# Transposes of the norm rows and of the SSD output: from TensorE to transposing DMAs in SyncE's queue

## The chip, the cores and the metric

The kernel runs on 8 cores of one Trainium2 chip. Each core does the same program on its own share of the batch and exchanges nothing with the others. The time is device microseconds of the slowest core, as the median of the runs: 3831.37 us over 3 runs (3823.96 to 4220.23).

Engine names: PE is TensorE (PEld its weight load), DVE is VectorE, ACT is ScalarE, POOL is GpSimd, SP is SyncE, which here only issues DMAs (SPq is its queue).

## The reference

One layer of a hybrid encoder, for two prompt streams of 4096 tokens and four sample streams of 16 tokens on each core, width 1024:

```
h    = rms_norm(x, norm_mix_w) * (1 + sc1) + sh1
u, z, xbc, dt = split(h @ w_in)
ya   = pool_mixer(u);   yb = ssd_mixer(z, xbc, dt)      # yb ends in a gated group norm
x    = x + g1 * (concat(ya, yb) @ w_out)
h    = rms_norm(x, norm_ffn_w) * (1 + sc2) + sh2
x    = x + g2 * (square(relu(h @ w_ff1 + b1)) @ w_ff2 + b2)
y    = rms_norm(x, final_norm_w)
```

`sh`, `sc` and `g` come from a conditioning vector per stream. `rms_norm` works along the channels of a token. The matrix products need the channels on the partitions.

## The kernel before

**Tiling.** A core has 17 tiles: 16 of 512 prompt tokens (four blocks of 128) and one with the 64 sample tokens. Weights in bf16 come from device memory as slabs of 1 MB into a ring of four buffers; a tile takes 27 slabs (4 of `w_out`, 7 of `w_in`, 8 of `w_ff1`, 8 of `w_ff2`). `ring_load(s)` in SyncE's program waits until PE is through with slab s - 4, then issues the load.

**Order of the work.** Each engine has one program, written out in order. One round of PE is: `outproj` of tile i (128 matmuls), `proj` of tile i+1 (a small `dt_mm`, then seven runs of 32 matmuls, one slab each, in four PSUM banks that ACT empties), and then 64 slots. Each slot has one group of eight matmuls of the feed-forward part of tile i (`ff1` in slots 0 to 31, `ff2` in 32 to 63) and a piece of the SSD scan of tile i+1 (`ssd_slot`; block b begins at slot 5 + 14 b).

**Norm rows.** `stats1` and `square2` on ACT get the sums of squares, `scale1`/`scale2` on DVE write the normalised rows, token on the partition, into `nbuf` (bf16, four blocks). In `norm_tr` PE turns them: 32 transposes of 128x128 into PSUM banks 4 to 7 (L438). `norm_evac` copies them to `h1` (part of the buffer `G1`) or `h2`, multiplied by the norm weight and with the shift added: PSUM groups 0 and 2 on ACT (4 instructions of 128x512, L740), 1 and 3 on DVE (4 instructions, L1045). For tile i+1 `norm1` stands in `outproj(i)` before its last 32 matmuls; `scale1` and `norm_evac` stand on DVE between `out_evac` 0 to 3 and 4 to 7. For tile i `norm2` stands in `proj(i+1)` ahead of its fifth run (`N2_POS`), and its DVE part in `proj` between `pool_windows(1)` and `taps(8)`. The conditioned weight differs by stream, so the sample tile takes 4 instructions of 16 tokens for each of the 8 channel groups.

**SSD output.** `ssd_yn` on DVE writes the normalised output of block b into `ynb` at slot 14 of the block (the next block's slot 0). `ssd_yt` turns it on PE (8 transposes, L643), four slots later, and `ssd_cat` on ACT copies it into `catT`, from which `outproj` reads it.

**Around it.** `nbuf` is shared: blocks 0 to 3 are also `xdt`, `xdtd`, `xD` and `ynb` of the SSD. `stats1` of the next tile waits until the last block of `ynb` has been read. In `proj`, ACT's first `x_evac` waits for POOL's last `add_x2`, which follows `out_evac` 7. DVE's `taps` feed ACT's `x_silu`, and ACT's later PSUM evacuations stand behind those.

Of the kernel before, what the change touches and what calls it, by code (L numbers as in the profile page):

```python
# [15 lines left out]
NT = 17  # L16
# [85 lines left out]
def build_program():  # L102
# [140 lines left out]
    def hst(t, b):  # L243
# [46 lines left out]
    ac_ysq, ac_yln, ac_yrs, dv_yn, pe_yt, ac_cat = (  # L290
        ev("ac_ysq", 4), ev("ac_yln", 4), ev("ac_yrs", 4), ev("dv_yn", 4), ev("pe_yt", 4), ev("ac_cat", 4))
# [73 lines left out]
    def tensor_program(e):  # L365
# [65 lines left out]
        def norm_tr(t, sc, done):  # L431
            for p in range(4):
                pt = bank(4 + p).bitcast(BF16)
                for k2 in range(2):
                    for b in range(t.nb):
                        w.wait_ge(*sc.at(t.i, b))
                        kc = 2 * p + k2
                        ins = e.transpose(out=pt[:, k2 * 512 + b * 128:k2 * 512 + b * 128 + t.bs],  # L438
                                          in_=nbuf[0:t.bs, b, kc * 128:(kc + 1) * 128],
                                          identity=ident_b[0:t.bs, 0:t.bs])  # L440
                ins.then_inc(done.sem, 1)

        def norm1(t):
            if t.i == 0:
                w.wait_ge(*dv_ada.at(7))
            else:
                w.wait_ge(*ac_cat.at(t.i - 1, 3))
                w.wait_ge(*dv_ht.at(t.i - 1, 3))
            norm_tr(t, dv_sc1, pe_n1)

        def norm2(t):
            if t.i + 1 < NT:
                w.wait_ge(*dv_dtr.at(t.i + 1))
                w.wait_ge(*ac_eall.at(t.i + 1))
            else:
                w.wait_ge(*ac_cat.at(t.i, 3))
                w.wait_ge(*dv_ht.at(t.i, 3))
            norm_tr(t, dv_sc2, pe_n2)

        def outproj(t):  # L460
            i = t.i
            for n2 in range(2):
                for kq in range(2):
# [10 lines left out]
                    for b in range(t.nb):  # L474
# [20 lines left out]
                        if t.p and t.og(n2, kq, b) == 11 and i + 1 < NT:  # L495
                            norm1(tiles[i + 1])
# [49 lines left out]
        def ssd_in(t, b):  # L546
# [13 lines left out]
            if b == 0 and i > 0:  # L560
                w.wait_ge(*dv_h2.at(i - 1, 0))
            elif b == 0:
                w.wait_ge(*ac_eall.at(0))
# [14 lines left out]
        def ssd_seg(t, b, k):  # L578
# [6 lines left out]
            elif k == 0 and i > 0:  # L585
                w.wait_ge(*dv_h2.at(i - 1, 1))
# [80 lines left out]
        def ff1(t, m):  # L667
# [36 lines left out]
        norm1(tiles[0])  # L704
# [4 lines left out]
        for t in tiles:  # L709
# [11 lines left out]
            else:  # L721
                norm2(t)
# [6 lines left out]
    def scalar_program(e):  # L729
# [62 lines left out]
        def stats1(t):  # L792
# [3 lines left out]
            else:  # L796
                w.wait_ge(*pe_yt.at(i - 1, 3))
# [7 lines left out]
        def square2(t, b):  # L805
            i = t.i
            if i + 1 < NT:
                w.wait_ge(*pe_n1.at(i + 1, 3))
            else:
                w.wait_ge(*pe_yt.at(i, 3))  # L810
# [15 lines left out]

        def norm_evac(t, h, wm, part, p, done, out):
            i = t.i
# [1094 lines left out]
```

## Time and profile before

| | |
|---|---|
| median of 3 runs | 3831.37 us |
| profiled execution | 3822.38 us |
| its span, slowest core | 3819.3 us |
| PE, DVE busy | 94%, 65% |
| ACT, POOL busy | 44%, 45% |
| granted TensorE clock, mean | 0.971 |
| DMA queue of SyncE | 48.2% of 16 engines |

The span runs from the first to the last instruction of the core. A line such as L369 is a line of the kernel; all matmuls share L369, and nearly all ACT work shares L740, so work is told apart by the buffers it writes and reads (`sb_h` is `h2`, `sb_G` holds `h1` and the feed-forward activations). In a timeline a row merges several instructions of one kind; the number in brackets is the engine's idle time before it and the instruction that ended it.

### The profile page before, as it was taken

How to read it: one execution, taken by the hardware profiler on the slowest of the kernel's cores; microseconds unless marked ns; L12 is line 12 of the kernel's file. 1: busy time of each engine (PE TensorE's matmuls, PEld its weight loads, DVE VectorE, ACT ScalarE, POOL GpSimd, SP SyncE). 2: the span in 40 equal slices, each digit the busy share in tenths (PEclk: the TensorE clock that was granted, in tenths of full speed). 3: DMA queues.
4: the chain of work that ended last, by engine and by line, in shares of the span. 5: the costliest groups of instructions: out<-in, count | busy, mean ns of one | idle time of the engine just before them, and what ended most of it. 6: DMA issues, size and time to landing. Idle time of an engine off the chain costs nothing.

```text
span 3819.3 us, 57631 instructions; the slowest of 8 cores (3798.8 to 3819.3 us)
## 1 busy us (share of the span) xinstructions
PE 3573.6 (94%) x19582; PEld 1691.9 (44%) x19582; DVE 2490.0 (65%) x2639; ACT 1676.5 (44%) x3170; POOL 1718.0 (45%) x1070
## 2 busy tenths in 40 slices
PE   6899999999999999999999999999999999999895
PEld 2334444444444444444444444444444444444442
DVE  2636658495776758495776859585776759585452
ACT  3424345363635445362545445353635445353422
POOL 0213535445463635444372635445363635444332
PEclk8987999999999999999999999999999999999898
DMA  9998744444344544455454545444454544444557
GB/s 244 211 241 206 166 166 166 165 145 177 142 167 156 175 165 170 162 114 181 170 186 162 176 157 176 155 153 163 148 177 155 177 157 175 155 123 172 179 173 258
DMA packets 111304, 655.25 MB, mean 172 GB/s; under 512 B 17998, under 2 KB 18638, under 8 KB 47648
## 3 DMA queue, kind: packets, MB, share of 16 engines
q1 hardware_dynamic: 109100, 627.42, 48.2%
q0 software_dynamic: 1920, 24.15, 4.6%
q8 instruction: 165, 2.70, 0.3%
q14 instruction: 119, 0.97, 0.1%
HBM read 626.60 MB, written 65.85 MB: 181 GB/s over the span
## 4 chain that ended last, share of the span: by engine, by line
PE 70%; DVE 12%; DMA 7%; issue 6%; ACT 4%; SPq 1%; POOL 0%; DVEq 0%; ACTq 0%; POOLq 0%
PE ps L369 68%; DVE sb_nbuf L1044 4%; DMA sb_ring<-wff_b 2%; DMA sb_G<-w_ada_r 2%; DVE sb_SM L1040 2%; DVE sb_G L1040 2%; DVE sb_xres L1048 1%; DVE sb_tst L1048 1%; ACT sb_G L740 1%; ACT sb_h L740 1%; PE ps L438 1%; DMA rows_s<-sb_rows 1%; PE ps L558 1%; PE ps L643 1%; DMA nconv_p<-sb_xlast 1%
## 5 line engine op out<-in xcount | busy, mean ns | idle before, releaser
L369 PE MATMUL ps<-sb_ring,sb_G 128*128 128x512 bf16 (+2 forms) x5248 | 1191.4, 380 | 16.8 <-DMA sb_ring<-wff_b 8.8
L369 PE MATMUL ps<-sb_h,sb_ring 128*128 128x512 bf16 (+1 forms) x4352 | 948.8, 373 | 30.4 <-DMA sb_ring<-wff_b 25.4
L369 PEld LDWEIGHTS ps<-sb_ring,sb_G 128*128 128x128 bf16 (+2 forms) x5248 | 505.9, 98 | 617.9 <-issue 44.6
L1434 POOL TENSOR_TENSOR sb_xres<-sb_xres,sb_tst 128x512 f32<-128x512 f32 x260 | 339.5, 1309 | 724.8 <-DVE sb_tst L1040 724.5
L369 PE MATMUL ps<-sb_G,sb_ring 128*128 128x512 bf16 (+1 forms) x2720 | 596.1, 380 | 59.3 <-ACT sb_G L740 42.6
L369 PEld LDWEIGHTS ps<-sb_h,sb_ring 128*128 128x128 bf16 x4352 | 410.0, 100 | 505.1 <-issue 49.6
L740 ACT ACTIVATE sb_G<-ps,sb_vecs 128x512 bf16<-128x512 f32 (+1 forms) x544 | 360.6, 664 | 568.8 <-PE ps L369 565.0
L1434 POOL TENSOR_TENSOR sb_xres<-sb_xres,sb_rows 128x1024 f32<-128x1024 f32 (+1 forms) x130 | 341.4, 2647 | 305.1 <-DVE sb_nbuf L1044 261.0
L1434 POOL TENSOR_TENSOR sb_G<-sb_G 128x512 bf16<-128x512 bf16 (+1 forms) x272 | 342.6, 1267 | 295.7 <-ACT sb_G L740 295.6
L369 PE MATMUL ps<-sb_ring,sb_catT 128*128 128x512 bf16 (+1 forms) x2080 | 463.5, 384 | 4.7 <-DMA sb_ring<-wout_b 4.7
L1040 DVE TENSOR_TENSOR sb_tst<-ps,sb_rows 128x512 f32<-128x512 f32 x260 | 179.2, 689 | 390.3 <-PE ps L369 384.8
L369 PEld LDWEIGHTS ps<-sb_G,sb_ring 128*128 128x128 bf16 x2720 | 261.2, 101 | 373.4 <-issue 113.8
L1048 DVE SCALAR_TENSOR_TENSOR sb_tst<-sb_G,sb_vecs,sb_tst 128x512 f32<-128x512 bf16 (+1 forms) x612 | 393.1, 716 | 5.9 <-ACT sb_tst L740 5.7
L1040 DVE TENSOR_TENSOR sb_G<-sb_G 128x512 bf16<-128x512 bf16 (+1 forms) x272 | 269.3, 994 | 165.2 <-ACT sb_G L740 164.4
L1434 POOL TENSOR_TENSOR sb_SM<-sb_mask_le,sb_a_t 128x1024 bf16<-128x1024 f32 (+1 forms) x136 | 277.5, 2059 | 216.1 <-DVE sb_catT L1048 192.8
L369 PEld LDWEIGHTS ps<-sb_ring,sb_catT 128*128 128x128 bf16 (+1 forms) x2080 | 205.2, 99 | 252.4 <-issue 27.1
L740 ACT ACTIVATE sb_G<-ps 128x512 bf16<-128x512 f32 (+1 forms) x340 | 198.5, 584 | 171.0 <-PE ps L369 155.4
L740 ACT ACTIVATE sb_nbuf<-sb_ytm 128x512 bf16<-128x512 f32 (+1 forms) x136 | 84.1, 620 | 409.1 <-DVE sb_ytm L1040 409.1
L1040 DVE TENSOR_TENSOR sb_SM<-sb_SM,sb_CBm 128x1024 bf16<-128x1024 bf16 (+1 forms) x136 | 194.6, 1434 | 41.4 <-ACT sb_SM L740 41.0
L1434 POOL TENSOR_TENSOR sb_nbuf<-sb_nbuf,sb_eall 128x1024 bf16<-128x1024 bf16 (+1 forms) x68 | 151.6, 2229 | 155.0 <-DVE sb_nbuf L1040 155.0
L740 ACT ACTIVATE sb_SM<-ps 128x512 bf16<-128x512 f32 (+1 forms) x264 | 148.7, 585 | 151.3 <-PE ps L369 151.1
L740 ACT ACTIVATE sb_XC<-sb_tst 128x512 bf16<-128x512 f32 (+1 forms) x204 | 124.0, 608 | 194.6 <-DVE sb_tst L1048 194.4
(129 smaller groups left out, 3650.7 us busy)
## 6 DMA issues: line engine op xcount, KB each, us to landing
sb_ring<-wff_b SPq DMA_DIRECT2D x272, 1024.0 KB, 4.9
sb_ring<-win_b SPq DMA_DIRECT2D x112, 1024.0 KB, 4.9
sb_ring<-wout_b SPq DMA_DIRECT2D x64, 1024.0 KB, 5.0
sb_xres<-xp SPq DMA_DIRECT2D x64, 512.0 KB, 8.3
y_p<-sb_xres SPq DMA_DIRECT2D x64, 512.0 KB, 8.9
sb_G<-xp SPq DMA_DIRECT2D x60, 512.0 KB, 7.5
sb_G<-w_ada_r SPq DMA_DIRECT2D x16, 1024.0 KB, 23.5
wff_b<-w_ff_r POOLq DMA_DIRECT2D x16, 1024.0 KB, 16.7
```

The lines of the kernel that those rows point to most:

```text
L369: return e.matmul(out, lhsT=lhsT, rhs=rhs, start=(k == 0), stop=(k == n - 1))
L438: ins = e.transpose(out=pt[:, k2 * 512 + b * 128:k2 * 512 + b * 128 + t.bs], in_=nbuf[0:t.bs, b, kc * 128:(kc + 1) * 128], identity=ident_ ...
L558: ins = e.transpose(out=pt[0:Q, kc * 128:(kc + 1) * 128], in_=XC[:, kc, c0:c1], identity=ident_b[:, :])
L643: ins = e.transpose(out=pt[:, kc * Q:(kc + 1) * Q], in_=ynb[0:Q, kc * 128:(kc + 1) * 128], identity=ident_b[0:Q, 0:Q])
L740: return e.activation(out=out, in_=in_, func=func, **kw)
L1040: return e.tensor_tensor(out=out, in0=in0, in1=in1, op=op)
L1044: return e.tensor_scalar(out=out, in0=in0, scalar1=s1, scalar2=None, op0=op0)
L1048: return e.scalar_tensor_tensor(out=out, in0=in0, scalar=scalar, in1=in1, op0=op0, op1=op1)
L1434: return e.tensor_tensor(out=out, in0=in0, in1=in1, op=op)
```

## The change

PE's `norm_tr` and `ssd_yt` are taken out, with ACT's `h1_evac`, `norm_evac` and `ssd_cat` and the waits on the PSUM banks that they used. SyncE issues `dma_start_transpose` from `nbuf` straight into `h1` and `h2`, four for each norm of a prompt tile, and from `ynb` into `catT`, four for each tile. Each moves 128 rows of 1024 bf16 values (256 KB). DVE's `norm_scale` then applies weight and shift in place in SBUF, 8 instructions of 128x512 for a prompt tile. `dt_mm` no longer waits for transposes, `stats1` and `ssd_rms` wait for the DMA to have read `ynb`.

In SyncE's program the DMAs stand between ring loads, and each waits for its block on DVE:

```diff
+        def norm1_tr(t):
+            for b in range(t.nb):
+                w.wait_ge(*dv_sc1.at(t.i, b))
+                if t.i == 0:
+                    w.wait_ge(*pe_ada.at(7))
+                e.dma_start_transpose(out=h1[:, :, b * 128:b * 128 + t.bs], in_=nbuf[0:t.bs, b, :]).then_inc(d_n1, 16)
+
+        def norm2_tr(t):
+            for b in range(t.nb):
+                w.wait_ge(*dv_sc2.at(t.i, b))
+                e.dma_start_transpose(out=h2[:, :, b * 128:b * 128 + t.bs], in_=nbuf[0:t.bs, b, :]).then_inc(d_n2, 16)
+
+        def y_tr(t, b):
+            w.wait_ge(*dv_yn.at(t.i, b))
+            e.dma_start_transpose(out=catT[:, 8:16, b * t.Q:(b + 1) * t.Q], in_=ynb[0:t.Q, :]).then_inc(d_cat, 16)
...
+        norm1_tr(tiles[0])
         for r in range(3):
             win_out(r)
...
             if not t.p:
+                norm2_tr(t)
                 for b in range(4):
                     state_out(t, b)
                 for s in range(S_F1[i], S_F2[i] + 8):
                     ring_load(s)
                 continue
-            for s in range(4):
+            for s in range(2):
+                ring_load(S_P[i + 1] + s)
+            norm1_tr(n)
+            for s in range(2, 4):
                 ring_load(S_P[i + 1] + s)
...
-            for s in range(4, 7):
+            for s in range(4, 6):
                 ring_load(S_P[i + 1] + s)
+            norm2_tr(t)
+            ring_load(S_P[i + 1] + 6)
             for s in range(7):
                 ring_load(S_F1[i] + s)
...
             ring_load(S_F1[i] + 7)
             ring_load(S_F2[i])
+            y_tr(n, 0)
...
-            for s in range(1, 8):
+            for s in range(1, 4):
                 ring_load(S_F2[i] + s)
-            for s in range(4):
+            y_tr(n, 1)
+            for s in range(4, 8):
+                ring_load(S_F2[i] + s)
+            y_tr(n, 2)
+            for s in range(3):
                 ring_load(S_O[i + 1] + s)
+            y_tr(n, 3)
+            ring_load(S_O[i + 1] + 3)
```

On DVE:

```diff
-        def norm_evac(t, h, wm, part, done, out):
-            i = t.i
+        def norm_scale(t, h, wm, part, out):
             w.wait_ge(dv_wm.sem, 2 + 2 * part)
-            for p in (1, 3):
-                w.wait_ge(*done.at(i, p))
-                pt = bank(4 + p).bitcast(BF16)
-                for k2 in range(2):
-                    kc = 2 * p + k2
-                    for s, a, z in halves(t):
-                        si = seq_of(t, s)
-                        ins = ts(h[:, kc, a:z], pt[:, k2 * 512 + a:k2 * 512 + z], wm[:, kc, si:si + 1], ALU.mult,
-                                 mod[:, part * 16 + kc, si:si + 1], ALU.add)
-                ins.then_inc(out.sem, 1)
+            w.wait_ge(*(n2_done(t) if part else n1_done(t)))
+            for kc in range(8):
+                for s, a, z in halves(t):
+                    si = seq_of(t, s)
+                    ins = ts(h[:, kc, a:z], h[:, kc, a:z], wm[:, kc, si:si + 1], ALU.mult,
+                             mod[:, part * 16 + kc, si:si + 1], ALU.add)
+            ins.then_inc(out.sem, 1)
```

On PE, `proj` waits for the scaled rows, and the transposes are gone:

```diff
-        norm1(tiles[0])
...
         def proj(t):
             i, T, Q = t.i, t.T, t.Q
-            w.wait_ge(*ac_h1.at(i, 1))
-            w.wait_ge(*dv_h1.at(i, 1))
+            w.wait_ge(*dv_h1.at(i))
+            if i == 0:
+                w.wait_ge(*dv_ada.at(7))
+            else:
+                w.wait_ge(*dv_y2.at(i - 1, 3))
             dt_mm(t)
...
-                    if r * 4 + j == N2_POS and i > 0:
-                        norm2(tiles[i - 1])
...
-                if b > 0 and o == 4:
-                    ssd_yt(t, b - 1)
-                if b == 3 and o == 15:
-                    ssd_yt(t, 3)
```

## Rows read from the trace of the kernel before

**Rows 1.** The page: span, busy time (share of the span) and instructions of each engine.

```profile
span 3819.3 us, 57631 instructions; the slowest of 8 cores (3798.8 to 3819.3 us)
PE 3573.6 (94%) x19582; PEld 1691.9 (44%) x19582; DVE 2490.0 (65%) x2639; ACT 1676.5 (44%) x3170; POOL 1718.0 (45%) x1070
```

**Rows 2.** The page: chain of work that ended last, share of the span by engine.

```profile
PE 70%; DVE 12%; DMA 7%; issue 6%; ACT 4%; SPq 1%; POOL 0%; DVEq 0%; ACTq 0%; POOLq 0%
```

**Rows 3.** Waits of PE: who for whom, us in total, times, longest us.

```profile
PE ps L369 <- ACT sb_G L740: 45.2, 17, 3.8
PE ps L369 <- DMA sb_ring<-wff_b: 34.2, 14, 6.4
```

**Rows 4.** Timeline of PE, tile 4's output projection: start us, us, instructions x count.

```profile
944.46 20.88 PE L369 MATMUL ps<-sb_ring,sb_catT 128*128 128x512 bf16 x96
965.18 1.95 PE L438 MATMUL ps<-sb_ident_b,sb_nbuf 128*128 128x128 bf16 x32
966.96 7.07 PE L369 MATMUL ps<-sb_ring,sb_catT 128*128 128x512 bf16 x32
973.87 0.95 PE L369 MATMUL ps<-sb_wdt,sb_G 128*128 128x16 bf16 x32
```

**Rows 5.** Timeline of all engines, same stretch; in brackets idle before and its releaser.

```profile
959.22 3.75 DVE L1044 TENSOR_SCALAR sb_nbuf<-sb_G,sb_rsd 128x1024 bf16<-128x1024 f32 x4
966.34 1.90 DVE L1045 TENSOR_SCALAR sb_G<-ps,sb_wm,sb_mod 128x512 bf16<-128x512 bf16 x4 [3.38 <-PE ps L438]
976.76 0.60 ACT L740 ACTIVATE sb_G<-ps 128x512 bf16<-128x512 f32 x1 [8.09 <-POOL sb_xres L1434]
```

**Rows 6.** Timeline of DVE, the next input projection.

```profile
991.79 6.96 DVE L1044 TENSOR_SCALAR sb_nbuf<-sb_xres,sb_rsd 128x1024 bf16<-128x1024 f32 x4 [3.58 <-ACT sb_rsd L740]
```

**Rows 7.** The same view, where PE stands still and where h2 is evacuated.

```profile
1010.04 7.03 PE L369 MATMUL ps<-sb_G,sb_ring 128*128 128x512 bf16 x24 [3.44 <-ACT sb_G L740]
1017.10 1.90 DVE L1045 TENSOR_SCALAR sb_h<-ps,sb_wm,sb_mod 128x512 bf16<-128x512 bf16 x4
```

**Rows 8.** Busy time by window: busy us of five engines, PEclk (granted clock), DMA share, GB/s.

```profile
1010.50:1013.90 3.40, 3.40 (x10) 1.20 (x9) 3.40 (x6) 1.55 (x4) 0.00 (x0) 0.50 0.00 0
1874.10:1880.90 6.80, 5.05 (x12) 1.81 (x13) 6.70 (x10) 4.45 (x9) 0.57 (x1) 0.50 0.00 0
```

**Rows 9.** Timeline of PE, one transpose group of the SSD output.

```profile
1080.23 0.61 PE L643 MATMUL ps<-sb_ident_b,sb_nbuf 128*128 128x128 bf16 x8
1080.67 3.62 PE L369 MATMUL ps<-sb_h,sb_ring 128*128 128x512 bf16 x16
```

**Rows 10.** Timelines of DVE and of SyncE's queue (SPq), the SSD stretch.

```profile
1074.84 0.87 DVE L1044 TENSOR_SCALAR sb_nbuf<-sb_ytm,sb_ssq 128x512 bf16<-128x512 f32 x2
1080.46 47.71 SPq L1635 DMA_DIRECT2D sb_ring<-wff_b  x7
```

**Rows 11.** The page: DMA issues by form, count, KB each, median us to landing.

```profile
sb_ring<-wff_b SPq DMA_DIRECT2D x272, 1024.0 KB, 4.9
y_s<-sb_xres SPq DMA_DIRECT2D x1, 256.0 KB, 2.9
npool_p<-sb_ulast SPq DMA_DIRECT2D x2, 60.0 KB, 20.6
```

**Rows 12.** Timeline of PE, the first tile's projection begins.

```profile
66.47 0.28 PE L393 MATMUL ps<-sb_ident_f,sb_fnwb 6*128 6x6 f32 x2
72.05 0.95 PE L369 MATMUL ps<-sb_wdt,sb_G 128*128 128x16 bf16 x32 [1.90 <-ACT sb_G L740]
```

**Rows 13.** Timelines of SPq and PE, the last tile.

```profile
3745.93 52.76 SPq L1635 DMA_DIRECT2D sb_ring<-wff_b  x16
3761.10 0.58 PE L438 MATMUL ps<-sb_ident_b,sb_nbuf 64*128 64x64 bf16 x8 [9.68 <-DVE sb_nbuf L1044]
3787.75 1.89 PE L369 MATMUL ps<-sb_ring,sb_G 128*64 128x512 bf16 x8 [1.71 <-DMA sb_ring<-wff_b]
3808.03 1.89 PE L369 MATMUL ps<-sb_ring,sb_G 128*64 128x512 bf16 x8 [0.68 <-DMA sb_ring<-wff_b]
```

More of the change, by code:

```diff
@@ L344, in ydone, with n1_done, n2_done, cat_done @@
         return d_xy[xslot(i, b)], xcount(i, b)
+    def n1_done(t):
+        return d_n1, 64 * t.i + 16 * t.nb
+    def n2_done(t):
+        return d_n2, 64 * t.i + 16 * t.nb
+    def cat_done(i, b):
+        return d_cat, 64 * i + 16 * (b + 1)
     def rowready(t):
@@ L494, in outproj @@
                         ins.then_inc(pe_o.sem, 1)
-                        if t.p and t.og(n2, kq, b) == 11 and i + 1 < NT:
-                            norm1(tiles[i + 1])
         def dt_mm(t):
@@ L559, in ssd_in @@
             ins.then_inc(pe_xt.sem, 1)
[L560 to L563, printed above, removed]
+            if b == 0:
+                w.wait_ge(*ac_eall.at(i))
             pt = bank(5).bitcast(BF16)
@@ L807, in square2 @@
             if i + 1 < NT:
-                w.wait_ge(*pe_n1.at(i + 1, 3))
+                w.wait_ge(*n1_done(tiles[i + 1]))
             else:
-                w.wait_ge(*pe_yt.at(i, 3))
+                w.wait_ge(*cat_done(i, 3))
             w.wait_ge(*po_x2.at(i, b))
@@ L825, in stats3 @@
             rstd(t, 8, ac_sq3, ac_ln3, ac_rs3)
-        def norm_evac(t, h, wm, part, p, done, out):
-            i = t.i
-            w.wait_ge(*done.at(i, p))
-            pt = bank(4 + p).bitcast(BF16)
-            for k2 in range(2):
-                kc = 2 * p + k2
-                for s, a, z in halves(t):
-                    si = seq_of(t, s)
-                    ins = act(h[:, kc, a:z], pt[:, k2 * 512 + a:k2 * 512 + z], AF.Identity,
-                              bias=mod[:, part * 16 + kc, si:si + 1], scale=wm[:, kc, si:si + 1])
-            ins.then_inc(out.sem, 1)
-        def h1_evac(t):
-            w.wait_ge(dv_wm.sem, 2)
-            for p in (0, 2):
-                norm_evac(t, h1, wm1, 0, p, pe_n1, ac_h1)
         def x_evac(t, m):
@@ L915, in proj @@
                 x_evac(t, m)
-                if pr is not None and m in (8, 9):
-                    w.wait_ge(dv_wm.sem, 4)
-                    norm_evac(pr, h2, wm2, 1, 2 * (m - 8), pe_n2, ac_h2)
             for m in range(4):
@@ L1006, in scalar_program @@
                 stats1(tiles[0])
-        h1_evac(tiles[0])
         proj(tiles[0])
@@ L1029, in scalar_program @@
                 rstd(t, 4, ac_sq2, ac_ln2, ac_rs2)
-                for p in (0, 2):
-                    norm_evac(t, h2, wm2, 1, p, pe_n2, ac_h2)
                 for m in range(32):
@@ L1213, in proj @@
             if pr is not None:
-                norm_evac(pr, h2, wm2, 1, pe_n2, dv_h2)
+                norm_scale(pr, h2, wm2, 1, dv_h2)
             taps(t, 8)
@@ L1350, in vector_program @@
         norm_weights(wm1, 8, V_NMW, 7)
-        norm_evac(tiles[0], h1, wm1, 0, pe_n1, dv_h1)
+        norm_scale(tiles[0], h1, wm1, 0, dv_h1)
         proj(tiles[0])
@@ L1362, in vector_program @@
                 scale1(n)
-                norm_evac(n, h1, wm1, 0, pe_n1, dv_h1)
+                norm_scale(n, h1, wm1, 0, dv_h1)
                 for j in range(4, 8):
@@ L1382, in vector_program @@
                 scale2(t)
-                norm_evac(t, h2, wm2, 1, pe_n2, dv_h2)
+                norm_scale(t, h2, wm2, 1, dv_h2)
                 for m in range(1, 32, 2):
@@ L1749, in sync_program @@
         chunk_in_a(1)
-        for kind, k in UNITS:
+        for u, (kind, k) in enumerate(UNITS):
             unit(kind, k)
+            if u in (10, 17, 24):
+                y_tr(tiles[0], (u - 10) // 7)
+        y_tr(tiles[0], 3)
         w.wait_ge(*dv_g2b.at(0))
```

89 lines of the change are left out of this document (15 added, 74 removed).

## The prediction

> **What bounds the kernel now.** I read the page first: PE is busy for 94% of the span, DVE for 65% [rows 1], and the chain of work that ended last lies 70% on PE [rows 2]. So an instruction taken off PE is worth its time, except where PE waits anyway. The waits of PE say where that is: 45.2 us behind ACT's evacuations in 17 waits, 34.2 us behind weight slabs [rows 3]. Then I read one round in the timeline, tile 3's feed-forward beside tile 4's projection and SSD. In the output projection PE runs without a gap from 944.5 to 973.9 [rows 4]. In the next projection it stands 3.44 us before 1010.04 [rows 7]: ACT's evacuations there stand behind DVE's taps, and DVE was held by the ACT statistics before 991.79 and 6.96 us of scaling [rows 6]. That stall is DVE's, once per round, and behind it the granted clock is 0.50 for 3.4 us, the lower level of 1.2 GHz [rows 8].
>
> **What comes off PE.** A norm's 32 transposes begin at 965.18, the next matmul at 966.96 [rows 4]: 1.78 us. Eight transposes of the SSD output take 0.44 us (1080.23 to 1080.67) [rows 9].
> - Norm 1 lies in the gapless stretch; for 15 full tiles after the first, 15 x 1.78 = 26.7 us saved, if `h1` is ready in time.
> - SSD output: 16 x 4 x 0.44 = 28.2 us, in stretches where PE runs through. Saved.
> - Norm 2 lies ahead of the 3.44 us stall, whose end DVE sets. PE gets there 1.8 us earlier and waits 1.8 us longer: 0. The half clock could last 6.8 instead of 3.4 us after a longer stop [rows 8], which costs 1.7 us more, up to 15 x 1.7 = 25 us; I leave that to the range, because the row after a 3.44 us stop has the shorter one.
> - ACT loses 8 evacuations and 4 copies a tile. It is 44% busy [rows 1]; its part in the stall is order, not load: 0.
>
> **What a transposing DMA costs.** No row shows one. Ends: a quarter of a 1 MB slab, which lands in 4.9 us, is 1.2 us; the other end is the 60 KB store that also consists of 1024 short runs, 20.6 us [rows 11]. A plain store of the same 256 KB lands in 2.9 us, and that is nearest by bytes and place. Four in a row overlap part of it: I take X = 2.0 us of SyncE's queue each, and 1.5 us until the last has landed.
>
> The Trainium skill speaks against this change: its page "VectorE: DVE Perf Modes", section "The three transpose paths", gives 390 ns for a 128x128 transpose on TensorE and 1309 ns for one by DMA, and advises TensorE where PSUM will do. The trace has 56 ns on PE for each of the 32 in a row, so the page's first figure is not what is saved here; the second, eight times per DMA, would be an X of about 10 us.
>
> **Is `h1` in time?** `scale1` begins at 959.22 and takes 3.75 us for four blocks [rows 5]; the first is ready at 960.2. Slab load S_P+1 goes before that, when half of the 128 matmuls are done (944.5 + 14 = 958.5), and S_P+2's buffer comes free only with the 96th, at 965.2 [rows 4], so SyncE is free. The DMAs end at 960.2 + 4X + 1.5. Then DVE scales: 8 instructions in SBUF. PSUM to bf16 takes 0.475 us (1.90 for 4) [rows 5, 7], SBUF fp32 to bf16 0.435 [rows 10]; below, nothing excludes half of it. I take 0.30, 2.4 us together; ends 1.5 and 3.8. So `h1` is ready at 964.1 + 4X; PE wants it at 973.87 - 1.78 = 972.1 [rows 4]. At X = 2.0 that is 972.1: **just in time**. Behind the waiting `norm_scale` on DVE stand `out_evac` 4 to 7, whose PSUM banks PE needs for the projection, then POOL's adds, and ACT's first evacuation waits for the last of those (before: 8.09 us idle until 976.76 [rows 5]). They follow `h1` by some 3 us plus an add, inside the first run of 32 matmuls.
>
> **The other places.**
> - Norm 2 in SyncE's queue: rows ready from 993.5 to 998.75 [rows 6], four DMAs till about 1002.5 by X = 2. Slab S_P+6 behind them is delayed some 4 us and needed after 1017: hidden. DVE wants `h2` at 1017 [rows 7]: 14 us of cover. DVE's own part goes from 1.90 to 2.4 us, and PE's waits for DVE in the first SSD block grow by 0.5 x 16 = 8 us (ends: -6 and +30).
> - SSD output: `ynb` of block 0 is ready at 1075.7, and the next slab behind it in the queue went at 1080.46 [rows 10]. `ynb` is written again a block later, 14 slots of about 2 us each, `outproj` reads `catT` at the round's end. Hidden. The last block has 1.5 us of DMA in front of the next tile's `stats1`: hidden too.
> - First tile: SyncE's queue waits for `pe_ada` 7, just after 66.47, then 4 x 2.0 + 1.5 + 2.4 gives 78.4; before, PE began at 72.05 [rows 12]: +6.4 us. Three `win_out` stores stand behind it and shift too, to about when PE can use the result.
> - Projection of the sample tile: seven short runs; S_P+6 now waits for `scale2` of tile 15: +3 us, ends 0 and 8.
> - **Last tile.** Before, the 16 slab loads began at 3745.93, in the shadow of norm 2, whose transposes run at 3761.10 [rows 13]. Now `norm2_tr` stands ahead of the state stores and of all 16. They start at 3761 + 2.0 + 3.4 (issue of four stores) = 3766.4. The loads at the end are paced 2.9 us per slab ((3808.03 - 3787.75) / 7) [rows 13]; 2 MB of stores take 5.8, then 16 x 2.9 + 1 us: the last matmuls at 3819.6 instead of 3808.0: +11.5 us.
>
> **Sum.** -26.7 - 28.2 + 8 + 6.4 + 3 + 11.5 = -26 us. Against the profiled 3822.4 (span 3819.3) that is 3796; the median of the runs shown lies 9 us higher, so 3805 us, 0.7% below 3831. A measurement of this kernel tells about 2% (77 us) from no change, so this counts as same.
>
> **Rivals.**
> 1. **`h1` comes late** (slower). Place: PE ahead of `dt_mm`. It decides from X = 2.0: beyond it each microsecond of X costs 4 per round, and the stop brings a half-clock stretch, 1.7 us. X = 3: 16 x 5.7 = +91 us, 3896. X = 4: 16 x 9.7 = +155, 3960. X = 5: 4024. For it: X is unseen, a transpose is made of 256-byte pieces instead of whole rows, and slab S_P+1, issued at 958.5, lands only at 963.4 (4.9 us [rows 11]). Against: the DMA engines are half idle. Chance 0.32; two in three of it above 3908, the rest within 2%.
> 2. **Pieces count, not bytes** (much slower). At 10 to 20 us each, `h1` is ready at 1004 to 1044, 32 to 72 us late, and SyncE's queue is held 120 to 240 us a round: +500 us and more, 4300 to 5000. The skill's 1309 ns would lead to its lower end. Against: the short runs of the 20.6 us store were of 60 bytes and queued behind slabs. Chance 0.09.
> 3. **The saving is taken back by DVE.** With 0.475 us per scaling instruction in SBUF, or POOL in its way, the first SSD block and the stall take 3 us a round: 16 x 3 = +48, 3850. Chance 0.12.
> 4. **More than the transposes is won**: the 3.44 us stop with its half clock shrinks, because ACT has 8 evacuations fewer, by 3 us a round: 3755. Nothing in the rows ties its end to those. Chance 0.04.
> The forecast keeps 0.43.
>
> **Numbers.** Faster by over 2%: 0.04. Slower: 0.09 + two thirds of 0.32 + a little of rival 3 = 0.32. Same: 0.64. The range: 3775 (sum with scaling at its low end and the first and last tile for less) up to 3980, which takes in rival 1 to X = 4.3; beyond lie rival 2 and the end of rival 1, and below it rival 4. The likeliest case alone has 3780 to 3850.
>
> **What the profile after would show.** Right: no gap on PE between the last matmul on `sb_catT` and `dt_mm`, transposing DMAs landing in 3 to 4 us, the stop on ACT's evacuations in `proj` grown from 3.4 to about 5.2 us, PE in the last tile waiting longer for slabs. Wrong: PE waiting on DVE's in-place scaling once per round, with `out_evac` 4 to 7 late behind it (rival 1); waits for `sb_ring` in every round (rival 2); growth of the DVE waits in the first SSD block (3).

## The result, and the profile after

The changed kernel is slower by 0.3%: time after over time before is 1.0032, 95% interval 1.0020 to 1.0045, so some 12 us on 3822. Some executions of either kernel are several per cent longer, at a lower granted clock on some cores, and the ratio leaves those out. The forecast was 0.7% faster. Both are changes of under 2%, but the sign is the other one, and the interval is narrow enough to say so. The profiled execution took 3827.5 us.

The page of the kernel after: span and instructions, busy time by engine, the granted clock by slice, SyncE's DMA queue (packets, MB, share of 16 engines), and the chain's share by engine.

```profile
span 3826.0 us, 54449 instructions; the slowest of 8 cores (3814.0 to 3826.0 us)
PE 3481.1 (91%) x17998; PEld 1604.0 (42%) x17998; DVE 2536.3 (66%) x2799; ACT 1510.7 (39%) x2942; POOL 1719.7 (45%) x1070
...
PEclk8988899999999999999999999999999999999896
...
q1 hardware_dynamic: 313132, 678.17, 56.3%
...
PE 62%; DVE 14%; DMA 9%; issue 7%; ACT 4%; SPq 3%; POOL 1%; DVEq 0%; ACTq 0%; POOLq 0%
```

Against [rows 1, 2]: PE is 92.5 us less busy, ACT 166 us less, and the span is 7 us longer. PE therefore idles about 99 us more. The chain of work that ended last still lies mostly on PE, with 62% where it had 70%; DVE, DMA and SyncE's queue have 2 points more each. For 198 transposing DMAs SyncE's queue has 204,000 packets more (109,100 before), about 1030 each. Where PE idles, the waits of PE say (who waits for whom, us in total, times, longest):

```profile
PE ps L378 <- ACT sb_G L693: 69.1, 15, 5.5
PE ps L378 <- DMA sb_ring<-wff_b: 51.9, 14, 25.1
PE ps L378 <- DVE sb_G L964: 45.8, 10, 27.1
PE ps L378 <- DVE sb_SM L959: 28.8, 15, 4.0
...
PE ps L378 <- ACT sb_Btm L693: 16.7, 1, 16.7
```

The first is the stop ahead of norm 2's old place, +24 us in all against [rows 3]. The next two rows hide single long waits: 25.1 us for a slab and 27.1 us for `h1` (L964 is `norm_scale`). The 16.7 us for `Btm` are one wait. Each of these long waits has its place at an end of the program.

**By stretches.** I take the start of each `outproj` as a mark (before on core 1, after on core 6, the slowest of each):

| stretch | before, us | after, us | difference |
|---|---|---|---|
| start to `outproj` of tile 0 | 272.4 | 280.6 | +8.1 |
| round 0 (to `outproj` of tile 1) | 243.0 | 266.0 | +23.1 |
| rounds 1 to 14 | 3020.4 | 2989.8 | -30.6 |
| of these, a plain one | 214.5 | 211.7 | -2.8 |
| round 15 (to `outproj` of the sample tile) | 202.1 | 199.7 | -2.4 |
| sample tile to the last matmuls | 70.1 | 78.9 | +8.8 |
| sum | 3808.0 | 3815.0 | +7.0 |

So the rounds after the first win 33 us, and the two ends lose 40. The last stretch ends where the last run of matmuls starts.

The other cores say the same. As medians over the eight cores, `outproj` of tile 1 begins at 508.3 us before and at 540.9 after (+32.6), rounds 1 to 14 take 3024.1 and 2988.1 (-36.0), and from the sample tile's `outproj` to the end PE needs 68.3 and 81.6 (+13.3). Round 0 took 225.3 to 243.0 us over the cores before and 246.4 to 273.2 after.

Rounds 1 to 14 won 30.6 us and not 14 x 2.8 = 39, because a few were not plain. Rounds 7 and 12 went from 214.0 and 214.5 us to 215.6 and 216.5. In both PE waited for `h1` (3.26 and 1.80 us), with 3.4 us of half clock behind it. Timelines of PE and of SyncE's queue, round 12:

```profile
2914.73 0.95 PE L378 MATMUL ps<-sb_wdt,sb_G 128*128 128x16 bf16 x32 [1.80 <-DVE sb_G L964]
2902.09 7.58 SPq L1542 DMA_TRANSPOSE sb_G<-sb_nbuf  x4
```

**A plain round after.** Timeline of the kernel after, tile 4's projection, selected engines:

```profile
970.21 27.79 PE L378 MATMUL ps<-sb_ring,sb_catT 128*128 128x512 bf16 x128
...
984.97 3.75 DVE L963 TENSOR_SCALAR sb_nbuf<-sb_G,sb_rsd 128x1024 bf16<-128x1024 f32 x4
...
985.79 6.73 SPq L1542 DMA_TRANSPOSE sb_G<-sb_nbuf  x4
992.94 20.69 SPq L1566 DMA_DIRECT2D sb_ring<-win_b  x4
...
994.63 2.68 DVE L964 TENSOR_SCALAR sb_G<-sb_G,sb_wm,sb_mod 128x512 bf16<-128x512 bf16 x8 [5.92 <-DMA sb_G<-sb_nbuf]
...
997.83 0.95 PE L378 MATMUL ps<-sb_wdt,sb_G 128*128 128x16 bf16 x32
...
1015.75 6.95 DVE L963 TENSOR_SCALAR sb_nbuf<-sb_xres,sb_rsd 128x1024 bf16<-128x1024 f32 x4 [1.47 <-ACT sb_rsd L693]
...
1016.58 7.42 SPq L1547 DMA_TRANSPOSE sb_h<-sb_nbuf  x4
...
1033.99 7.96 PE L378 MATMUL ps<-sb_G,sb_ring 128*128 128x512 bf16 x24 [5.22 <-ACT sb_G L693]
```

All 128 matmuls of `outproj` run without a gap, and `dt_mm` follows. Four transposing DMAs occupy SyncE's queue for 6.73 us; with 1.23 us for the last one, one follows the other after (6.73 - 1.23) / 3 = 1.83 us in the mean. `h1` is ready at 994.63 + 2.68 = 997.3, and PE is through at 998.0, so it is just in time. The stop in `proj` is 5.22 us, where [rows 7] had 3.44. The granted clock behind it (window: busy us of PE, PEld, DVE, ACT and POOL with counts, then PEclk, DMA share, GB/s):

```profile
1032.60:1039.40 6.80, 5.41 (x13) 1.90 (x14) 6.70 (x10) 4.82 (x10) 0.57 (x1) 0.50 0.01 2
```

That is 6.8 us at the lower of the two levels (1.2 GHz), in place of 3.4 [rows 8]. The 24 matmuls take 7.96 instead of 7.03 us [rows 7]: 0.9 us a round.

**The first tiles.** Timeline of the kernel after, tile 0's SSD and its output projection, then round 0:

```profile
183.86 24.34 SPq L1551 DMA_TRANSPOSE sb_catT<-sb_nbuf  x1
...
199.30 0.55 POOL L1317 DMA_DIRECT2D wff_b<-w_ff_r  x1
...
216.39 0.63 ACT L693 ACTIVATE sb_nbuf<-sb_ytm 128x512 bf16<-128x512 f32 x1 [24.10 <-DMA sb_catT<-sb_nbuf]
...
220.74 1.01 PE L378 MATMUL ps<-sb_SM,sb_mask_gt_b 128*128 128x512 bf16 x2 [16.71 <-ACT sb_Btm L693]
...
328.06 13.46 SPq L1542 DMA_TRANSPOSE sb_G<-sb_nbuf  x4
...
330.69 0.52 POOL L1317 DMA_DIRECT2D wff_b<-w_ff_r  x1
...
343.61 2.68 DVE L964 TENSOR_SCALAR sb_G<-sb_G,sb_wm,sb_mod 128x512 bf16<-128x512 bf16 x8 [13.64 <-DMA sb_G<-sb_nbuf]
...
346.55 1.00 PE L378 MATMUL ps<-sb_wdt,sb_G 128*128 128x16 bf16 x32 [27.07 <-DVE sb_G L964]
...
366.54 33.59 SPq L1547 DMA_TRANSPOSE sb_h<-sb_nbuf  x4
...
378.13 1.01 POOL L1317 DMA_DIRECT2D wff_b<-w_ff_r  x2
...
402.32 2.68 DVE L964 TENSOR_SCALAR sb_h<-sb_h,sb_wm,sb_mod 128x512 bf16<-128x512 bf16 x8 [11.24 <-DMA sb_h<-sb_nbuf]
...
407.49 8.93 PE L378 MATMUL ps<-sb_ring,sb_G 128*128 128x512 bf16 x32 [9.62 <-DMA sb_ring<-win_b]
```

One transposing DMA, which later takes 1.23 us to issue, held SyncE's queue for 24.3. While it was under way ACT could not write `ynb` (24.10 us idle), its next piece, the evacuation of `Btm`, came late, and PE stood 16.7 us. Norm 1 of tile 1 took the queue 13.5 us and norm 2 of tile 0 33.6 us, where a plain round has 6.7 and 7.4; PE stood 27.1 and 9.6 us behind them.

Not every one is held. POOL's queue converts `w_ff` in device memory in this time, with a pause from 273 to 331 us, and tile 0's last two SSD output DMAs lie in the pause and took 1.25 and 1.23 us. Of norm 1's four three took 1.2 to 1.3 us. The fourth was issued just after POOL's copy at 330.69, took 9.3 us and was through at 341.5; that copy landed at 341.6. Of norm 2's four the single issues took 8.1, 5.0, 1.3 and 19.0 us. SyncE's own queue is not empty either: ahead of the DMA at 183.86 stood five weight loads that had not landed.

### The profile page after: what moved, and what is told of

It is laid out like the page before. It is cut to its first block, busy times and chain, and to the rows that moved or that the text cites. A ratio compares the mean times of both kernels' runs of the same rounds, so it can differ in the third digit from the quotient of the medians.

```text
span 3826.0 us, 54449 instructions; the slowest of 8 cores (3814.0 to 3826.0 us)
## 1 busy us (share of the span) xinstructions
PE 3481.1 (91%) x17998; PEld 1604.0 (42%) x17998; DVE 2536.3 (66%) x2799; ACT 1510.7 (39%) x2942; POOL 1719.7 (45%) x1070
## 4 chain that ended last, share of the span: by engine, by line
PE 62%; DVE 14%; DMA 9%; issue 7%; ACT 4%; SPq 3%; POOL 1%; DVEq 0%; ACTq 0%; POOLq 0%
PE ps L378 61%; DVE sb_nbuf L963 5%; DVE sb_SM L959 2%; DMA sb_ring<-wff_b 2%; DMA sb_G<-xp 2%; DVE sb_G L959 1%; DMA sb_G<-sb_nbuf 1%; ACT sb_nbuf L693 1%; DVE sb_xres L967 1%; SPq L1542 1%; ACT sb_G L693 1%; DMA sb_G<-w_ada_r 1%; DMA sb_catT<-sb_nbuf 1%; SPq L1547 1%; POOL sb_xres L1349 1%
## 5 line engine op out<-in xcount | busy, mean ns | idle before, releaser
L378 PE MATMUL ps<-sb_G,sb_ring 128*128 128x512 bf16 (+1 forms) x2720 | 610.8, 388 | 96.6 <-ACT sb_G L693 68.0
L378 PE MATMUL ps<-sb_ring,sb_catT 128*128 128x512 bf16 (+1 forms) x2080 | 453.8, 380 | 10.4 <-DMA sb_catT<-sb_nbuf 9.2
L959 DVE TENSOR_TENSOR sb_G<-sb_G 128x512 bf16<-128x512 bf16 (+1 forms) x272 | 283.2, 1046 | 152.1 <-ACT sb_G L693 150.4
```

The lines of the kernel that those rows point to most:

```text
L378: return e.matmul(out, lhsT=lhsT, rhs=rhs, start=(k == 0), stop=(k == n - 1))
L959: return e.tensor_tensor(out=out, in0=in0, in1=in1, op=op)
```

## The experiments

Theory after the first look: the steady rounds did as forecast, and the loss is in tiles 0 and 1 (transposing DMAs held up by other traffic) and in the last tile (slab loads behind `norm2_tr`). Rival: the loss is spread over the rounds, and the ends are a few us each.

The mixed kernels have both paths, one chosen per tile. Their edits are given in short: N1D, N2D and YD are the conditions on the tile number i under which norm 1, norm 2 and the SSD output go by DMA. Marks are starts of `outproj`, as above, on the slowest core.

**1. Ends given back to PE.** The first also gives back the last norm 2, the second only the first tiles.

```diff
-N1D, N2D, YD = all tiles
+N1D, N2D, YD = (2 <= i <= 16), (1 <= i <= 15), (i >= 1)    # e1_mid
+N1D, N2D, YD = (i >= 2), (i >= 1), (i >= 1)                # e2_early_pe
```

> Norm 1 of tiles 0 and 1, norm 2 of tile 0, the SSD output of tile 0 and norm 2 of the last tile are turned by PE as before; all the rest by DMA. Theory A (the rounds in the middle gain 2.8 us each, the first two tiles give back 31 us and the last 9): the gain stands alone, 14 x 2.8 = 39 us below the kernel before, ratio 0.990. Theory B (the transposes cost a little everywhere, by slower slabs and a lower clock): ratio 0.998 to 1.003, with the loss turning up in other rounds.

> Only tiles 0 and 1 are given back to PE (norm 1 of 0 and 1, norm 2 and SSD output of 0); the last tile keeps its DMA. Theory A: 31 us less than the changed kernel, 9 more than with the last tile given back too: ratio to before 0.992 to 0.994, output projection of tile 1 at about 515 us as before. Theory B: ratio 0.999 to 1.003.

Measured: 0.9927 (0.9908 to 0.9946) and 0.9938 (0.9920 to 0.9957). Both beat both kernels. In the first, round 0 took 231.7 us, later plain rounds 211.7 to 212.1, the end 70.6. In the second, round 0 took 227.2 and the end 79.6. The ends are where the gain was lost. The 0.990 expected of the first lies just outside its interval: it won about 28 us and not 39. Its slowest core took 2995.4 us for rounds 1 to 14 (median of the eight 2986.5) and waited for `h1` up to 5.2 us. The intervals of the two ratios overlap, so what the last norm 2 is worth stands on the marks (9 us; 12.7 in the medians over the cores) and not on the ratios.

**2. Which part of the first tiles.** The changed kernel, with only tile 0's SSD output back on PE.

```diff
-YD = all tiles
+YD = (i >= 1)
```

> The changed kernel with only the SSD output of tile 0 turned by PE. If the four y_tr of tile 0 are what holds SyncE's queue, and through it ACT and the statistics of tile 1 (theory A1), 20 us or more of the 31 go: ratio to before 0.997 to 0.999, and norm 1 of tile 1 no longer waits 27 us. If the norms' own DMAs behind slab loads are the cause (theory A2), under 8 us go: ratio 1.001 to 1.003, and the 27 us wait stays near 20.

Measured: 0.9988 (0.9961 to 1.0014), span 3795.9 us. The wait for `Btm` was gone, `outproj` of tile 0 began at 280.3 and round 0 took 261.9 us, with 16.0 us for `h1` of tile 1 and 8.1 for a `win_b` slab. The ratio moved by 0.0044 of the 0.0094 that giving back all of tiles 0 and 1 is worth, both known to about 0.003 only. On the slowest core `outproj` of tile 1 began only 4.4 us earlier than in the changed kernel (542.2 for 546.6). The medians over the eight cores are the firmer figure: 508.3 before, 540.9 changed, 521.5 here, 502.4 with all of tiles 0 and 1 on PE. So tile 0's SSD output is about half the early loss (19.4 of 38.5 us), and the norms' DMAs the rest.

**3. The last tile.** State stores and the first four slab loads go ahead of `norm2_tr`.

```diff
-                norm2_tr(t)
                 for b in range(4):
                     state_out(t, b)
-                for s in range(S_F1[i], S_F2[i] + 8):
+                for s in range(S_F1[i], S_F1[i] + 4):
+                    ring_load(s)
+                norm2_tr(t)
+                for s in range(S_F1[i] + 4, S_F2[i] + 8):
                     ring_load(s)
```

> The changed kernel, but in the last tile the state stores and the first four slab loads stand ahead of norm2_tr. Theory: the loads are late because the queue waits for scale2; PE's 25 us wait for the first slab shrinks to about 12 (what h2 takes), and the end comes 7 to 10 us earlier than in the changed kernel, 1.000 to 1.002 of before. Rival (the tail is paced by 16 slabs however they start, or the four loads hold the transposing DMA): under 2 us.

Measured: 1.0068 (1.0034 to 1.0102); the gain did not come. The last tile itself took 72.4 us instead of 78.9, 6.5 less, but round 0, which this edit does not touch, took 290.6. Timelines of this kernel's queue and DVE, then of PE:

```profile
3750.63 3.38 SPq L1737 DMA_DIRECT2D sb_ring<-wff_b  x4
3761.73 1.51 SPq L1716 DMA_TRANSPOSE sb_h<-sb_nbuf  x1
...
3771.09 6.30 DVE L1114 TENSOR_SCALAR sb_h<-sb_h,sb_wm,sb_mod 128x16 bf16<-128x16 bf16 x32 [9.44 <-DMA sb_h<-sb_nbuf]
...
3777.65 2.56 PE L419 MATMUL ps<-sb_h,sb_ring 128*128 128x64 bf16 x45 [25.53 <-DVE sb_h L1114]
```

Behind four slabs the transposing DMA of 64 rows is waited for 9.44 us, where the changed kernel waits 2.88 us for it. The slabs came early and `h2` late: PE still waited 25.53 us, now for `h2`. Round 0 has the same instructions in the changed kernel and this one, and took 246.4 to 273.2 us over the cores of the one and 244.7 to 290.6 over those of the other. Before it took 225.3 to 243.0. The change makes that round long and also uncertain, and so the ratio, from three executions here, does not tell what the last tile is worth.

**4. The parts alone, in plain rounds.** Tiles 2 to 15 only, one part by DMA, all else on PE.

```diff
+N1D, N2D, YD = (2 <= i <= 15), none, none     # e5_n1only
+N1D, N2D, YD = none, none, (2 <= i <= 15)     # e6_yonly
+N1D, N2D, YD = none, (2 <= i <= 15), none     # e10_n2only
```

> Norm 1 of tiles 2 to 15 alone goes by transposing DMAs; norm 2, the SSD output and norm 1 of tiles 0, 1 and 16 stay on TensorE. Theory (the transposes are a plain subtraction in a gapless stretch, X of 1.83 us leaves h1 just in time): the rounds of tiles 2 to 14 are 1.8 us shorter than before, less 0 to 0.7 us of wait for DVE: 214.5 - 1.5 = 213.0 us, and the first two rounds are as before, so the whole is some 20 us shorter. Rival (the saving in the rounds comes from ACT and DVE being relieved, not from PE): the round stays at 214 to 214.5, since only 4 of ACT's 20 evacuations and copies per tile are gone.

> The SSD output of tiles 2 to 15 alone goes by transposing DMAs; both norms and the other tiles stay on TensorE. Theory: 4 x 0.44 = 1.8 us a round comes off PE, rounds of 214.5 - 1.8 = 212.7 us, with the same stop of 3.4 us on ACT in the projection and the same 3.4 us of half clock. Rival (a slab queued behind the SSD output's DMAs comes late and PE waits for it): 214 us or more, with waits for the ring in most rounds.

> Norm 2 of tiles 2 to 15 alone goes by transposing DMAs; norm 1, the SSD output and the other tiles stay on TensorE. Theory: the 1.8 us off PE come back in the stop on ACT (3.4 to 5.2 us), with 6.8 instead of 3.4 us at half clock behind it and DVE's 8 scalings instead of 4 evacuations: rounds of 214.5 + 0 to 2.5 = 214.5 to 217 us, so this part of the change wins nothing or loses. Rival (ACT's and DVE's relief shortens the stop): 211 to 213.5 us. By subtraction: all three parts together have 211.7, the norm 1 part alone 213.6 and the SSD output alone 212.7 in their plain rounds, which leaves +0.1 us for this one if parts add.

Measured in the shortest recurring rounds, against 214.5: norm 1 213.6 (-0.9; some 213.1, others 216), SSD output 212.7 (-1.8), norm 2 214.3 (-0.2). They sum to -2.9, the whole change had -2.8. All of rounds 1 to 14, as medians over the cores, give -9.5, -25.2 and -7.0 us, so 0.7, 1.8 and 0.5 a round. The SSD output is the 1.76 us of transposes, entire. Norm 1 gives half of its 1.78: in plain rounds PE is busy 1.6 us less, and idles 0.6 to 0.9 us more. A round of 216.6 us has two stretches of 6.8 us at half clock, where one of 213.5 has a single one of 3.4. Norm 2 gives next to nothing; the stop that takes it back, in this kernel and, for comparison, in that of the SSD output alone:

```profile
1009.13 7.12 PE L419 MATMUL ps<-sb_G,sb_ring 128*128 128x512 bf16 x23 [5.21 <-ACT sb_G L804]
```

```profile
998.35 8.13 PE L419 MATMUL ps<-sb_G,sb_ring 128*128 128x512 bf16 x24 [3.43 <-ACT sb_G L804]
```

The second has the shorter stop, but in this round 6.8 us of half clock as well, so its 24 matmuls take 8.13 us and not 7.03; most of its other rounds have 3.4.

**5. The slack of `h1`.** A second transposing DMA of the same rows ahead of each of norm 1's, into h2's buffer, as SBUF has no room for another.

```diff
+                if 3 <= t.i <= 15:
+                    ...
+                    e.dma_start_transpose(out=h2[...], in_=nbuf[0:t.bs, b, :]).then_inc(d_n, 16)
                 e.dma_start_transpose(out=h1[...], in_=nbuf[0:t.bs, b, :]).then_inc(d_n, 16)
```

> The changed kernel, with one more transposing DMA of the same rows (into h2's buffer, which is free then) ahead of each of norm 1's for tiles 3 to 15, so eight instead of four stand in SyncE's queue there. Theory (each holds the queue 1.83 us, h1 has no slack at four): h1 comes 4 x 1.83 = 7.3 us later in each round, PE's wait for DVE ahead of dt_mm goes from 0.7 to about 8 us, with a half-clock stretch of 3.4 to 6.8 us behind it that costs half of itself: rounds of 211.7 + 7.3 + 1.7 to 3.4 = 221 to 222.5 us. Rival (there was slack, or the engines behind make up for the delay in the same round): rounds of 212 to 215 us.

Measured: plain rounds of 216.3 to 219.6 us, 5 to 8 more than 211.7. Its timeline, DVE and PE:

```profile
1013.04 2.67 DVE L1114 TENSOR_SCALAR sb_G<-sb_G,sb_wm,sb_mod 128x512 bf16<-128x512 bf16 x8 [11.30 <-DMA sb_G<-sb_nbuf]
...
1015.97 1.00 PE L419 MATMUL ps<-sb_wdt,sb_G 128*128 128x16 bf16 x32 [4.94 <-DVE sb_G L1114]
```

DVE waits 11.30 instead of 5.92 us, and PE 4.94 where the changed kernel has no wait in this round, with 3.4 us at the lower clock behind it:

```profile
1016.00:1019.40 3.40, 3.40 (x39) 1.75 (x40) 2.23 (x5) 0.00 (x0) 2.94 (x3) 0.50 0.61 255
```

The theory's size was too large: eight in a row occupy 12.0 us of queue, 1.5 each, so a doubled count does not double the time. But there is no slack: of the 5.4 us by which `h1` came later PE waited 4.9. The rival of 212 to 215 falls.

**6. What holds the queue.** First, four plain copies of 1 MB in device memory, in SyncE's own queue, ahead of the second block's SSD output DMA; then the same issued only when that block is ready, so that the DMA stands right behind.

```diff
+            if 3 <= n.i <= 14:
+                w.wait_ge(*dv_yn.at(n.i, 1))          # e11_queue_hold only
+                for q in range(4):
+                    e.dma_start(out=xtra[n.i - 3, q], in_=win_b[q]).then_inc(d_x, 16)
             y_tr(n, 1)
```

> The changed kernel, with four plain copies of 1 MB each in device memory, which nobody waits for, issued just ahead of the second block's SSD output DMA in tiles 3 to 14. Theory (a transposing DMA holds SyncE's queue behind transfers under way, which is what cost the first tiles): that DMA's own issue goes from 1.23 us to about 10 us (4 MB at some 2.9 us each, doubled by reading and writing), the slabs behind it go out that much later, and the one behind a copy in another engine's queue would not matter. Rival (the issue has a fixed cost, the first tiles' 24 us come from something else in them): it stays at 1.2 to 2 us, and only its landing grows. Either way the round may grow by a few us where a slab comes late.

> As the run with four copies ahead of the second block's SSD output DMA, but the copies are issued only once that block is ready, so that the transposing DMA stands right behind them. Theory (it holds SyncE's queue behind transfers under way): its issue takes 10 to 25 us instead of 1.23 (it was 3.2 us when it came 6 us behind the last copy's issue). Rival (the hold in the first tile came from the kind of loads there, not from their amount): 3 to 5 us.

Measured: 1.5 to 9.6 us in the twelve rounds of the first, and 1.4 to 7.0 in those of the second. The first comes near its expected 10 us in two rounds, the second nowhere reaches its 10 to 25. One of the longest of each, the first kernel's first:

```profile
1550.76 8.65 SPq L1724 DMA_TRANSPOSE sb_catT<-sb_nbuf  x1
...
1573.60 2.56 SPq L1934 DMA_DIRECT2D xtra<-win_b  x4
1576.20 6.61 SPq L1725 DMA_TRANSPOSE sb_catT<-sb_nbuf  x1
```

By these two kernels the own queue looks too weak a cause. But the changed kernel has a long hold in tile 8's SSD, 1250 us after POOL's last copy, with only SyncE's queue at work. Timeline of SyncE's queue there:

```profile
1717.73 11.50 SPq L1572 DMA_DIRECT2D y_p<-sb_xres  x4
1729.32 8.31 SPq L1566 DMA_DIRECT2D sb_ring<-wff_b  x2
1737.73 13.29 SPq L1551 DMA_TRANSPOSE sb_catT<-sb_nbuf  x1
```

The kernel with the SSD output alone has 15.17 us at the same place. Ahead of it stand the small stores at the end of a prompt stream, four stores of 512 KB and two slabs, and these stores and slabs take 18 to 27 us to land. One of the plain slab loads is itself held 7.84 us. So traffic in its own queue can hold a transposing DMA for 13 to 15 us, and a plain one too.

What the first tiles have beside it is POOL's queue:

```diff
+                    if 2 <= i <= 13 and s == CAST_SLOT:     # POOL, CAST_SLOT = 31
+                        for q in range(3):
+                            e.dma_start(out=xtra[i - 2, q], in_=wff1_d[q]).then_inc(d_x2, 16)
...
+            if 3 <= n.i <= 14:                        # SyncE
+                w.wait_ge(*dv_yn.at(n.i, 1))
+                if n.i % 2:
+                    e.dma_start(out=xst[n.i - 3].rearrange("k p f -> p k f"),    # 1024 pieces of 256 bytes
+                                in_=ynb[0:128, :].rearrange("p (k f) -> p k f", k=8)).then_inc(d_x, 16)
             y_tr(n, 1)
```

> The changed kernel, with three converting copies of 1 MB from POOL's DMA queue (fp32 to bf16 in device memory, as POOL issues them in the first two tiles), which nobody waits for, in slot 31 of the rounds of tiles 2 to 13, shortly before the second block's SSD output DMA. In half of these rounds a plain store of the same 256 KB in 1024 pieces of 256 bytes goes ahead of the transposing DMA in SyncE's queue. Theory (what held SyncE's queue in the first two tiles is the other queue: a transposing DMA's some 1040 short packets take turns with its long ones on the same 16 engines): the issue of that transposing DMA takes 8 to 25 us, where four plain copies in its own queue made it 1.4 to 6.6 us and none 1.23; the plain store in short pieces is held as long, if it is the pieces that count. Rival (neither queue matters, it is something in the first tiles alone): 1.2 to 5 us. The round grows with the hold, by slabs that come late.

Timeline of this kernel, POOL's and SyncE's queues; the first four rows are one round with the plain store, the fifth is of the next round, without it:

```profile
921.93 1.52 POOL L1680 DMA_DIRECT2D xtra<-w_ff_r  x3
...
935.25 0.38 SPq L1939 DMA_DIRECT2D xst<-sb_nbuf  x1
935.68 19.85 SPq L1730 DMA_TRANSPOSE sb_catT<-sb_nbuf  x1
968.80 1.23 SPq L1730 DMA_TRANSPOSE sb_catT<-sb_nbuf  x1
...
1154.59 5.72 SPq L1730 DMA_TRANSPOSE sb_catT<-sb_nbuf  x1
```

Measured: in the six rounds without the store the issue takes 5.4, 5.7, 10.4, 11.3, 12.7 and 12.8 us; in the six with it 16.3 to 24.8 us. In the same kernel it takes 1.23 us 33 us later, when POOL's copies (21.8 us to landing) are through. The store in 1024 pieces, issued at the same moment, is through in 0.38 us itself, and lands after 18.6. So POOL's copies lengthen the issue from 1.23 to as much as 12.8 us in a steady round: shown. With 1024 short pieces ahead in its own queue as well it is 16.3 to 24.8. Short pieces alone do not make a DMA slow to issue: the plain store has them and takes 0.38 us. The last of norm 2's four in tile 0 (19.0 us) had the same two neighbours: POOL's copies, and short pieces ahead in its own queue, from two transposing DMAs that had not landed.

Four things stay open. The 24.3 us of the first tile had POOL's copies and five long loads of its own queue around it, a pair that no run repeats. The store in 1024 pieces was only run beside POOL's copies. No run takes POOL's copies out of the first tiles. And what the issue waits for inside the queue is not seen; that it is whatever ahead of it has not been taken in is an inference.

The Trainium skill has a rule that fits the part with POOL: "DMA: Bandwidth & Descriptors", section "Queues, rings and completion order", says that each DMA engine takes turns between queues a packet at a time. If so, short packets cede as many turns to the other queue's long ones as they are in number, which is my inference. The runs with POOL's copies agree with it in direction; none shows single turns, and tile 8's hold came without a second queue.

**7. Norm 2 left on PE.** The version of the first experiment without its norm 2 part.

```diff
-N1D, N2D, YD = (2 <= i <= 16), (1 <= i <= 15), (i >= 1)
+N1D, N2D, YD = (2 <= i <= 16), none, (i >= 1)
```

> Norm 1 of tiles 2 to 16 and the SSD output of tiles 1 to 16 by transposing DMAs; norm 2 always on TensorE, as are the first two tiles' norms. Theory (norm 2 wins nothing, its DMAs and longer half clock cost): rounds of 214.5 - 0.9 - 1.8 = 211.8 us or a little less, against 211.8 with norm 2 moved too; ratio 0.990 to 0.994, the same as the version with norm 2 moved (0.9927) within the intervals. Rival (moving norm 2 pays by relieving ACT): 213 us or more a round, ratio 0.996 or more.

Measured: no ratio, as only two executions can be compared, 3781.6 and 3788.2 us beside a median of 3809.3 before, which is 0.993 to 0.994. Plain rounds took 211.0 to 213.0 and now and then up to 214.9 us, against about 211.7 with norm 2 moved. Rounds 1 to 14 took 2992.3 us as the median over the cores, with norm 2 moved 2986.5. It is not better than the first version, and in the whole time not shown to be worse.

## Why the prediction was wrong

**The step that failed is "First tile": +6.4 us.** It priced norm 1 of tile 0 alone, by a steady X, and left out the rest of the first two tiles: `y_tr(tiles[0], b)` among weight loads, and norm 2 of tile 0 and norm 1 of tile 1. Measured: +5.3 us to the first `dt_mm` (77.32 for 72.05 [rows 12]), as priced, and then +26 us more to `outproj` of tile 1, 31.2 in all.

**A second term was too good: the rounds.** The sum takes 2.9 us a round from every one. By place it has +3.5 us up to `outproj` of tile 1 (6.4 less round 0's 2.9), -41 for rounds 1 to 14, about 0 for round 15 and +11.5 for the last tile. Measured are +31.2, -30.6, -2.4 and +8.8. The first pair differs by 28 us, which is the sign; the second by 10 us, of which 9 are rounds 7 and 12, where `h1` came late.

What failed behind the first tile's term: the same X = 2.0 was taken for "SSD output: Hidden" and "norm 2: 14 us of cover". That holds in plain rounds; at tile 0 the cover is a block of the scan, and one DMA took 24 us. The trace of before had the warning: POOL's copies of `w_ff` are in its first 450 us, and the page has the DMA engines at 80% and more in its first four slices (382 us), while I reasoned from "the DMA engines are half idle", which is a mean over the span.

Point by point:
- **X = 2.0 us**: 1.83 measured in a plain round; from `scale1`'s start to `h1` 12.3 us for a forecast of 12.9. `h1` **just in time**: right in most rounds, and experiment 5 shows how exactly. Rival 1 (late) came in small: on the slowest core PE waited 0.2 to 1.8 us in seven rounds and 3.3 in tile 8's, on another core up to 3.1 in one round. At tile 1 it was 27.1 us.
- **Norm 1, 1.78 a round**: alone it gave 0.9. The mechanism holds, the term was twice too large; in its plain rounds PE is busy 1.6 us less but idles 0.6 to 0.9 more, in one of them 0.75 us for `h1`.
- **SSD output, 1.76 a round**: 1.8.
- **Norm 2, 0**: -0.2. Stop "3.44 to about 5.2": 5.22. The half clock of 6.8 us came in every plain round but one, and that cost 0.9 us in the row, not 1.7. It should stand in the sum; something of the same size, which I did not trace, made up for it.
- **DVE's scaling**: 0.33 us each for 0.30 taken. Growth of the DVE waits in the SSD "8 us": PE's waits for DVE on `sb_SM`, `sb_ytm` and `sb_CBm` sum to 28.8 + 16.0 + 14.3 = 59.1 us, 50.7 before: +8.4.
- **A plain round**: -2.8 for (26.7 + 28.2 - 8) / 16 = -2.9; all of rounds 1 to 14 -2.2 in the mean (-2.6 in the medians over the cores).
- **Last tile, +11.5**: +8.8 from `outproj` to the end (+13.3 in the medians over the cores). The mechanism is seen, as PE waits 25.1 us for its first slab. **Sample tile's projection, +3**: round 15 is 2.4 us shorter, like the others, so nothing.
- **Rival 2** (pieces count, not bytes; 10 to 20 us each): wrong in the steady rounds. Its 10 to 20 us are seen in some DMAs of tiles 0 and 1, but not in all, so pieces alone are not the cause; what else is under way counts. I had put it at 0.09 for all rounds or none; a rival "early tiles only, +30 us" was missing.
- **Two rules of the Trainium skill.** The 1309 ns for a 128x128 transpose by DMA ("VectorE: DVE Perf Modes", "The three transpose paths") would make 10.5 us of each of these DMAs of eight, as an estimate; alone one lands in 3.2 us (`catT`, median) and the next follows after 1.83. Here the measurement decides. The Trainium skill's page "Advanced Engine Details and Errata", section "X-Bar Transpose (TRN2)", has transposing DMAs as fast as plain ones; in plain rounds the 3.2 us stand beside 2.9 for the plain store of the same bytes [rows 11], and that agrees. The first tiles do not decide it: the held one landed after 32 us, and so did the plain 1 MB load issued just ahead of it.

The DMA queues after, as issues with the median us to landing:

```profile
sb_ring<-wff_b SPq DMA_DIRECT2D x272, 1024.0 KB, 5.6
...
wff_b<-w_ff_r POOLq DMA_DIRECT2D x16, 1024.0 KB, 15.5
...
sb_catT<-sb_nbuf SPq DMA_TRANSPOSE x68, 3.2
sb_G<-sb_nbuf SPq DMA_TRANSPOSE x65, 4.2
sb_h<-sb_nbuf SPq DMA_TRANSPOSE x65, 3.2
```

Slabs now land in 5.6 us for 4.9 before [rows 11], which costs nothing in a plain round.

## What to carry to other kernels

A cost per round times the number of rounds is only good for the rounds that are alike: price the first and last tile from their own rows, and look there at what the DMA queues carry. A transposing DMA is cheap when little else is in flight (1.2 us of queue) and can be dear when its own queue or another is full (5 to 25 us), and all that stands behind it in its engine's program pays. So the choice between PE and DMA can be made per tile, and here the mixed kernel is 0.7% faster than before, where the uniform one is 0.3% slower.

## What the runs showed of the hardware that was not expected

- The issue of a transposing DMA of 128x1024 bf16 takes 1.23 us of SyncE's queue alone, 1.83 from one to the next for four, 1.4 to 9.6 behind four plain copies of 1 MB in its own queue, 13.3 and 15.2 behind a prompt stream's last stores and two slabs there, 5.4 to 12.8 beside three converting copies of POOL's queue, and 16.3 to 24.8 with a store in 1024 pieces ahead as well. A plain store in 1024 pieces takes 0.38.
- Such a DMA leaves about 1030 packets in the records.
- DVE's scaling of 128x512 in bf16 in place in SBUF takes 0.33 us, against 0.475 from PSUM [rows 5].
- In the kernel before, the stops of 3.4 us in the projection went with 3.4 us at granted clock 0.50 in eight rounds, and with none in three. After the change, the stops of 5.2 to 5.8 us went with 6.8 us in thirteen rounds and with 3.4 in one.
